# Attention: scores from stacked keys, the row of maxima placed one key block later, a second burst of constant products

### What is the reference?

```python
def masked_softmax(s, mask):                      # first block, causal or by compressed blocks
    s = jnp.where(mask, s.astype(jnp.float32), -jnp.inf)
    m = jnp.max(s, axis=-1, keepdims=True)
    ...
    e = jnp.exp(s - m)
    d = jnp.sum(e, axis=-1, keepdims=True)
    return e / jnp.where(d > 0, d, 1.0)

def attend(q, k, v):                              # second block, 768 keys
    ...
        s = jnp.einsum('bqhgd,bkhd->bhgqk', qblk, k, preferred_element_type=jnp.float32) * scale
        p = jax.nn.softmax(s, axis=-1).astype(v.dtype)
        return jnp.einsum('bhgqk,bkhe->bqhge', p, v)
```

### What was edited?

The raw scores take their stationary queries from all 128 rows of `q_twice` and their keys from all 128 rows of `k_both` (high and low parts), so they wait for the low part of the keys too. The row of maxima of the next item is placed, and copied, after the second key block of an item and not after the first (where an item has more than one). And `warm_up` is called once more in each call of `attention`, before the row of item 8 where there are side branches, before that of item 2 elsewhere.

```diff
--- before.py
+++ after.py
@@ -881,26 +881,26 @@
                 bank = at % 2
                 if n == 0:
                     pe.wait_ge(q_high, qs_by[i] + x.first_q)
-                    pe.wait_ge(k_high, ks_by[i] + x.first_k)
+                    pe.wait_ge(k_lowered, ks_by[i] + x.first_k)
                 if at >= 2:
                     pe.wait_ge(max_read, at - 1)
-                qt = lambda t: q_twice[0:HD, x.q, t * P:(t + 1) * P]
+                qt = lambda t: q_twice[:, x.q, t * P:(t + 1) * P]
                 if kind == "small":
                     for t in range(ST):
-                        nc.tensor.matmul(scores[:, bank, t * 32:t * 32 + x.pad], qt(t), k_one[0:HD, x.k, 0:x.pad],
+                        nc.tensor.matmul(scores[:, bank, t * 32:t * 32 + x.pad], qt(t), k_both[:, x.k, 0:x.pad],
                                          start=True, stop=True)
                         mm = nc.tensor.matmul(scores[:, bank, t * 32:t * 32 + x.keys], C.ident_b[:, :],
                                               own_mask[0][:, t, 0:x.keys], start=False, stop=True, skip_group_check=True)
                 elif kind == "row":
                     n = (t + 1) * P if x.kind == "causal" else min(S, x.keys)
-                    mm = nc.tensor.matmul(scores[:, bank, 0:n], qt(t), k_one[0:HD, x.k, 0:n], start=True, stop=True)
+                    mm = nc.tensor.matmul(scores[:, bank, 0:n], qt(t), k_both[:, x.k, 0:n], start=True, stop=True)
                     if x.kind == "causal":
                         mm = nc.tensor.matmul(scores[:, bank, n - P:n], C.ident_b[:, :], C.mask_q[:, :],
                                               start=False, stop=True, skip_group_check=True)
                 else:
                     for u in range(2):
                         w = x.keys - S
-                        mm = nc.tensor.matmul(scores[:, bank, u * w:(u + 1) * w], qt(t + u), k_one[0:HD, x.k, S:x.keys],
+                        mm = nc.tensor.matmul(scores[:, bank, u * w:(u + 1) * w], qt(t + u), k_both[:, x.k, S:x.keys],
                                               start=True, stop=True)
                 mm.then_inc(scores_made, 1)
 
@@ -908,6 +908,8 @@
                 pe.wait_ge(minus_made, i + 1)
                 if i:
                     pe.wait_ge(row_placed, i)
+                if i == (n_q if side else 2):
+                    warm_up(nc, C, row)
                 for t in range(ST):
                     mm = nc.tensor.matmul(row[0:1, t * P:(t + 1) * P], minus[:, i % 4, t:t + 1], C.ident_r[:, :],
                                           start=True, stop=True)
@@ -987,7 +989,7 @@
                 late = [] if i == 0 else list(range(ST if wide else items[i - 1].kt))
                 for j in range(x.kt):
                     shift(i, j)
-                    if j == 0 and i + 1 < N:
+                    if j == min(1, x.kt - 1) and i + 1 < N:
                         place(i + 1)
                     left = x.kt - j
                     for n in ahead[:-(-len(ahead) // left)]:
@@ -1179,9 +1181,9 @@
                     nc.scalar.activation(prob[0:x.kw[j], i % 2, j, x.q0[j]:S],
                                          shifted[0:x.kw[j], (block0[i] + j) % 2, x.q0[j]:S],
                                          ACT.Exp, scale=HD ** -0.5).then_inc(exp_read, 1)
+                    if j == min(1, x.kt - 1) and i + 1 < N:
+                        placed(i + 1)
                     if j == 0:
-                        if i + 1 < N:
-                            placed(i + 1)
                         if not wide and not side and i >= 2:
                             copy_sums(i - 2)
                         if i + LEAD + 1 < N:
```

### Where does the old version spend its time?

The page is one execution under the profiler, slowest core; times in us unless marked ns, Lnnn a source line. Parts: engine busy times, 40 slices in busy tenths (PEclk is TensorE's granted clock), DMA queues, the critical chain, the costliest instruction groups (busy, mean ns, idle before and its releaser), DMA issues. The chain is left out here.

```text
span 3793.8 us, 42758 instructions
## 1 busy us (share of the span) xinstructions
PE 3215.9 (85%) x15076; PEld 2359.0 (62%) x15076; DVE 2260.5 (60%) x3979; ACT 1396.2 (37%) x2491; POOL 1103.1 (29%) x781
## 2 busy tenths in 40 slices
PE   6879989997969988999498999563499999999997
PEld 4735668875844567878277646343476677666664
DVE  3136533365314634347563433597998999998887
ACT  2133433322214433321323323211566666666211
POOL 0021100000002100000001110243788888888663
PEclk8967999998985999999798959786599999999998
DMA  3330023352431012335135011112589999999996
GB/s 126 123 88 5 23 72 94 98 185 100 153 103 31 1 56 83 98 130 176 41 120 150 1 35 45 62 39 87 165 320 372 367 404 404 372 380 382 390 409 271
DMA packets 206835, 622.42 MB, mean 164 GB/s; under 512 B 31504, under 2 KB 65072, under 8 KB 200752
## 3 DMA queue, kind: packets, MB, share of 16 engines
q1 hardware_dynamic: 132912, 351.47, 26.9%
q0 software_dynamic: 73728, 268.47, 18.7%
HBM read 599.02 MB, written 20.84 MB: 163 GB/s over the span
## 5 line engine op out<-in xcount | busy, mean ns | idle before, releaser
L110 PE MATMUL psum<-sbuf 128*128 128x512 f32 (+1 forms) x2704 | 1016.1, 376 | 182.8 <-POOL sbuf L1988 84.2
L111 PE MATMUL psum<-sbuf 128*128 128x512 f32 (+1 forms) x2704 | 951.8, 352 | 0.0
L112 PE MATMUL psum<-sbuf 128*128 128x512 f32 (+1 forms) x2704 | 950.6, 352 | 0.0
L110 PEld LDWEIGHTS psum<-sbuf 128*128 128x128 f32 x2704 | 520.0, 192 | 290.4 <-POOL sbuf L1988 86.2
L111 PEld LDWEIGHTS psum<-sbuf 128*128 128x128 f32 x2704 | 520.1, 192 | 100.6 <-issue 35.2
L112 PEld LDWEIGHTS psum<-sbuf 128*128 128x128 f32 x2704 | 519.2, 192 | 67.8
L1206 POOL TENSOR_TENSOR sbuf<-sbuf 64x768 fp32r<-64x768 f32 (+2 forms) x22 | 29.2, 1329 | 1693.5 <-ACT sbuf L1152 1693.5
L2184 PE MATMUL psum<-sbuf 128*128 128x512 f32 x1024 | 494.6, 628 | 16.7 <-DVE sbuf L2360 16.7
L2133 POOL DMA_INDIRECT sbuf<-peer_u,sbuf x256 | 396.8, 1550 | 64.4 <-issue 44.1
L2312 DVE CUSTOM_DVE_ANT_0 sbuf<-sbuf 128x1024 f32<-128x1024 f32 x256 | 378.7, 1508 | 32.7 <-DMA sbuf<-peer_u,sbuf 32.0
L2319 DVE SCALAR_TENSOR_TENSOR sbuf<-sbuf 128x1024 f32<-128x1024 f32 x252 | 339.8, 1386 | 33.7 <-DMA sbuf<-peer_v,sbuf 33.7
(11 more groups left out here) (276 smaller groups left out, 4822.9 us busy)
## 6 DMA issues: line engine op xcount, KB each, us to landing
sbuf<-peer_ut SPq DMA_DIRECT2D x128, 512.0 KB, 8.2
sbuf<-peer_v SPq DMA_DIRECT2D x128, 512.0 KB, 6.7
sbuf<-w_ffn SPq DMA_DIRECT2D x88, 512.0 KB, 3.6
sbuf<-w_mod SPq DMA_DIRECT2D x24, 1024.0 KB, 5.1
sbuf<-w_down SPq DMA_DIRECT2D x16, 1408.0 KB, 6.2
sbuf<-w_fm SPq DMA_DIRECT2D x38, 512.0 KB, 4.4
sbuf<-w_out SPq DMA_DIRECT2D x24, 512.0 KB, 3.7
sbuf<-w_tm SPq DMA_DIRECT2D x10, 1024.0 KB, 5.7
```

What stands on the lines that cost most here:

```text
L110: nc.tensor.matmul(acc, w_high(k), x_high(k), start=(k == 0), stop=False)
L111: nc.tensor.matmul(acc, w_high(k), x_low(k), start=False, stop=False)
L112: mm = nc.tensor.matmul(acc, w_low(k), x_high(k), start=False, stop=(k == kt - 1))
```

### How fast was the old version?

| | us |
|---|---|
| median of three executions | 3768.74 |
| lowest, highest | 3768.41, 3772.03 |
| the profiled execution: span | 3793.8 |

### What was expected?

It took the grouped-query attention as bound by an always busy matrix engine paced by the granted clock. Terms 17.7 - 2 + 6 - 4 gave about 17 us gained, so 3752 us, range 3733 to 3777.

### What happened to the run time?

Run time went down by 1.7%.

The changed kernel took 3705.31 us, median of four executions (3701.9 to 3708.78), against 3770.39 us of the kernel before beside it: a ratio of 0.9826, 95% interval 0.9812 to 0.984. The profiled execution of the changed kernel took 3703.38 us, with a span of 3701.5 us.

The account below looks back on a forecast made before the run.

Parts of the forecast that it names:

- the stacked keys: Scores of all attention calls, keys' high and low parts on 128 array rows: no more columns, no time of their own.
- The second burst: Repeated 18 products lift the clock: 17.7 us gained in grouped-query attention, about 3 in each first-block layer, 2 lost elsewhere.
- The long stretch: Grouped-query attention at the lower clock: 53.4 us to 2272.6, 15.4 key blocks, to become 29.1 us.
- The later placing: Row of maxima placed later takes a wait off at item starts, worth under 1 us.
- The wait for the lowered keys: First scores wait for the keys' low part, at most 1.8 us on GpSimd, at four starts: up to 4 us lost.

### Why was the prediction wrong?

The direction was right, the time was not: 3752 us forecast, 3705 measured. **The main cause of the gain was priced at nothing: putting the scores on all rows of the array. That alone brought 64 us (3709.9 against 3774.05 us), as much as the whole change.** The step that failed is the one that said the stacked keys take no more columns and therefore have no time of their own. It counted columns only. A score product on 64 rows stood between products on 65 and 128 rows. The load of its stationary operand did not run behind the product ahead of it, nor the next load behind it: in a key block of 512 queries at the upper clock that cost 0.33 us out of 1.89 (1.56 after), at the lower clock, without values, 0.59 us out of 1.87. That it is the form, and not the number of rows at work or the low part of the keys, was shown by scores on 65 rows of the old keys: 3700.2 us.

How the 64 us divide is less sure. An estimate by the upper clock, 0.33 us for each of the 96 key blocks of the second block, is 32 us. In single profiles, with the stacked keys alone, the two layers were 14.8 and 17.5 us shorter, the differential attention 7.6 and the grouped-query attention 39.5 us; this sums to more than the medians give, and the last holds an earlier rise of the clock as well (23 us after the call's first product instead of 87). What part of the gain the clock had is not shown, but it was not all: by an estimate from the mean granted clocks, at most 34 of the 74 us that 65 rows brought. The rows to see the cost by lay in the profile before the change: the load of the scores began 0.32 us after the product ahead had, and the load of the values only when the values did, while the load of the 65-row product began 0.23 us before its own.

The Trainium skill has a rule that bears on it, on its page TensorEngine Tiling (Array Packing), under Key Properties: "Mode switching requires drain". Under Available Configurations the page lists 64 rows as a mode with two row tiles and 128 rows as the mode without; if a lone 64-row product runs in that mode, it switches twice. The traces fit this, with 0.10 us lost ahead of it and 0.18 us behind it, and nothing of the kind lost on 65 rows; that the array drains they do not show.

**The second burst was to bring most, 17.7 us in the grouped-query attention and 6 us in the layers. It brought nothing on balance.** Alone it left the time where it was (3779.4 against 3774.05 us, ratio 0.9991 to 1.0034), and beside the stacked keys it cost 17 us (3688.0 without it, 3705.3 with it). Three things went wrong.

- The long stretch was taken from one execution: in the profile before, the grouped-query attention stood at the lower clock for 75 us in one piece. That execution, 3793.8 us, was longer than every timed one, and its mean granted clock, 0.881, was below all of theirs (0.883 to 0.891, median 0.887). An estimate from these clocks is some 50 us less at the lower level in a usual execution; in which stage, no trace shows.
- The clock did not stay up everywhere. With the burst alone it rose 5 us after the burst's start and stayed up in the grouped-query attention, as forecast, but in layer 0 it fell back after 6 us and was up again only 20 us later. The four bursts took 26 us themselves, and what they lifted was worth 20 us at most, by an estimate from the mean granted clocks (0.887 before, 0.8925 with the burst alone).
- With shorter key blocks the clock rises by itself: in the grouped-query attention of the changed kernel it was up at 2160, before the burst began at 2163.25, so 4.25 us of products were added to a stage that was bound by TensorE.

**The later placing was put at under 1 us in all.** Beside the stacked keys it was worth 22 us (3709.9 to 3688.0 us), with scores on 64 rows 31 us (3779.4 to 3748.7, both with the second burst). The wait that it relieves, for the maxima, was in the profile before the change, with 13.4 us in layer 0's attention alone; the prediction did not price it from there.

**The wait for the lowered keys was foreseen in the wrong place**: 4 us at the four starts. It came up in the middle of the differential attention, where lowering stands behind additions in GpSimd's queue: two idle stretches of TensorE of 5.3 us, and 6.8 us at the lower clock that began in each.

### What carries over to other kernels?

Look for products on 64 rows among products on more: if the load of such a product starts only with the product itself, and the load behind it too, filling its rows up (65 were enough here) can be worth far more than a count of columns says. A row that all later work of a queue stands behind is better placed when its input is surely there than as early as possible. Products put in to lift the clock are priced against several executions, and against their own time: where the clock rises by itself, or falls back, they are added time.

### What did the runs show of the hardware that was not expected?

A stage can hold TensorE at the lower level of 1.2 GHz with no idle time in the rows: in the grouped-query attention of the kernel before, every window of 4 us from 2204 to 2272 but one had it busy for 4.00 us (that one for 3.97) at a clock of 0.50, and at 2272.8 it rose in the middle of an item with the same mix of products. In that stage the clock was up for good 23 to 24 us after the first product in the three kernels with stacked keys, and after 31 us with 65 rows; on 64 rows it took 34 to 35 us with the second burst and 87 us without, in one profile of each. What makes it rise in such a stage stays open; so does whether a 64-row product drains the array, or only holds back the loads, since both would give the same rows. The later placing without either of the other parts was not tried.
